# Plain pairs of the feed-forward part: transposes ahead of the up chunk's evict, two low parts between the younger group's transposes, no copy of the tile

### What is the reference?

```python
a, b = jnp.split(rms_norm(x, norm_ffn) @ w_gate_up, 2, axis=-1)   # 2048 -> 2 x 5632
return x + (jax.nn.silu(a) * b) @ w_down                          # 5632 -> 2048
```

### What was edited?

In a plain pair VectorE's order becomes: transposes of j-2 with one low part after each, their subtraction, the evict of b(j-1), two low parts, transposes of j-1 with two low parts after each, their subtraction, two low parts. Before, it was four low parts, the evict, the two sets of transposes with one low part after each, four low parts. ACT's calls move accordingly, with the silu of a(j) now ahead of the younger group's high part. In the two plain pairs of a layer that prepare operand sums, ACT no longer copies `tr` to `a_raw`; VectorE forms `a_raw` from the high and low parts. The down projection waits for one release of `tr` less.

```diff
@@ tensor
                     if groups == PART:
                         n.add("s")
-                        pe.wait_ge(tr_free, n.at("tr", 1))
+                        pe.wait_ge(tr_free, n.at("tr"))
@@ scalar
-            def copy_first():
-                act.wait_ge(tr_done, n.at("tr", 1))
-                act.activation(a_raw, tr[:, :, :], ACT.Copy).then_inc(a_copied, 1)
...
                             split(1)
                             silu_sums(j - 1)
-                            split(7)
-                            if j - 2 == j0 and groups == PART:
-                                copy_first()
+                            split(3)
                             op_plain(m_hi[:, kts((j - 2) % PART), :])
-                            split(4)
+                            split(8)
+                            silu_acc(j)
+                            split(2)
                             op_plain(m_hi[:, kts((j - 1) % PART), :])
-                            silu_acc(j)
-                            split(4)
+                            split(2)
@@ vector
-                def turn_inner(j, copied=False):
+                def turn_inner(j, after=1):
                     for part in range(QUADS):
                         turn(rows_of(inner_rows(j)), part)
-                        split(1)
-                    if copied:
-                        n.add("copied_a")
-                        dve.wait_ge(a_copied, n.at("copied_a"))
+                        split(after)
                     op_plain(kts(j % PART))
...
-                def operand_sums(to):
+                def operand_sums(to, hi, lo):
+                    dve.tensor_tensor(a_raw, hi[:, 0:4, :].bitcast(F32), lo[:, 0:4, :].bitcast(F32), ALU.add)
+                    dve.drain()
...
                         elif j == PAIRS[p][0]:
                             add_x(p - 1, NC - 1, 4, 0)
-                        else:
+                        elif j % 2:
                             split(4)
                             take_b(j - 1)
                         if j % 2:
                             seven_first_sums()
                             gate_pair(j)
                         else:
-                            turn_inner(j - 2, j - 2 == j0 and groups == PART)
-                            turn_inner(j - 1)
+                            turn_inner(j - 2)
+                            take_b(j - 1)
+                            split(2)
+                            turn_inner(j - 1, 2)
                             n.add(f"acc{FFN_ACC['a', j]}")
+                            split(1)
                             if j - 2 == j0 and groups == PART:
-                                split(2)
-                                operand_sums(m_sums)
-                                split(2)
-                            else:
-                                split(4)
+                                operand_sums(m_sums, m_hi, m_lo)
+                            split(1)
```

More of the change, by code:

```diff
@@ L238, in trunk @@
         stored, x_final = sem("stored"), sem("x_final")
-        t_ready, a_copied, s_sums = sem("t_ready"), sem("a_copied"), sem("s_sums")
+        t_ready, s_sums = sem("t_ready"), sem("s_sums")
         s_hi_ready, s_ready, first_copied = sem("s_hi_ready"), sem("s_ready"), sem("first_copied")
@@ L1619, in _ @@
                             split(4)
-                            dve.tensor_tensor(a_raw, h_hi[:, 0:4, :].bitcast(F32), h_lo[:, 0:4, :].bitcast(F32), ALU.add)
-                            dve.drain()
-                            operand_sums(h_sums)
+                            operand_sums(h_sums, h_hi, h_lo)
                             split(4)
```

### What does the profiler show before the change?

The page is one execution under the profiler, slowest core; times in us unless marked ns, Lnnn a source line. Parts: engine busy times, 40 slices in busy tenths (PEclk is TensorE's granted clock), DMA queues, the critical chain, the costliest instruction groups (busy, mean ns, idle before and its releaser), DMA issues.

```text
span 2726.6 us, 30388 instructions
## 1 busy us (share of the span) xinstructions
PE 2705.5 (99%) x11982; PEld 2227.7 (82%) x11982; DVE 2126.4 (78%) x2741; ACT 1339.8 (49%) x1599; POOL 119.7 (4%) x90
## 2 busy tenths in 40 slices
PE   9999999999999999999999999999999999999999
PEld 7888888888877878787888888888888778787877
DVE  7888566688788887888878885666888788878885
ACT  6555444444544545444454654444454444444443
POOL 0001000122000000000000010001210000000000
PEclk9999999999999999999999999999999999999999
DMA  9554555555555555456555545555555555455554
GB/s 368 193 199 154 188 196 200 198 187 213 187 201 186 200 183 201 186 200 224 194 185 187 197 148 188 205 207 189 184 202 185 202 184 202 178 201 193 201 194 142
DMA packets 77805, 533.77 MB, mean 196 GB/s; under 512 B 8896, under 2 KB 9152, under 8 KB 15072
## 3 DMA queue, kind: packets, MB, share of 16 engines
q1 hardware_dynamic: 74800, 523.67, 52.9%
q0 software_dynamic: 2288, 7.47, 1.0%
q10 hardware_dynamic: 576, 0.71, 0.1%
HBM read 529.72 MB, written 2.10 MB: 195 GB/s over the span
## 4 chain that ended last, share of the span: by engine, by line
PE 84%; DVE 11%; ACT 2%; DVEq 1%; issue 1%; DMA 0%; ACTq 0%; POOL 0%; SPq 0%
PE acc L388 25%; PE acc L390 25%; PE acc L389 25%; DVE tr L1082 5%; DVE w_lo L1003 4%; PE acc L429 1%; PE acc L427 1%; PE acc L428 1%; ACT w_hi L663 1%; PE tr L428 1%; PE tr L427 1%; PE tr L429 1%; PE acc L500 1%; DVEq L1076 1%; DVEq L1534 0%
## 5 line engine op out<-in xcount | busy, mean ns | idle before, releaser
L1003 DVE TENSOR_TENSOR w_lo<-raw,w_hi 128x1024 fp32r<-128x1024 f32 x927 | 1137.7, 1234 | 498.2 <-ACT w_hi L663 463.2
L663 ACT ACTIVATE w_hi<-raw 128x1024 fp32r<-128x1024 f32 x903 | 950.7, 1060 | 1073.2 <-PE acc L390 1053.0
L388 PE MATMUL acc<-w_hi,b_hi 128*128 128x512 f32 x1808 | 708.1, 392 | 8.4 <-DVE w_lo L1003 6.2
L388 PE MATMUL acc<-w_hi,a_hi 128*128 128x512 f32 x1800 | 704.9, 392 | 7.0 <-DVE w_lo L1003 5.9
L389 PE MATMUL acc<-w_lo,b_hi 128*128 128x512 f32 x1808 | 704.6, 390 | 0.0
L390 PE MATMUL acc<-w_hi,b_lo 128*128 128x512 f32 x1808 | 704.4, 390 | 0.0
L389 PE MATMUL acc<-w_lo,a_hi 128*128 128x512 f32 x1800 | 701.4, 390 | 0.0
L390 PE MATMUL acc<-w_hi,a_lo 128*128 128x512 f32 x1800 | 701.3, 390 | 0.0
L388 PEld LDWEIGHTS acc<-w_hi,b_hi 128*128 128x128 f32 x1808 | 339.6, 188 | 89.1 <-DVE w_lo L1003 12.3
L388 PEld LDWEIGHTS acc<-w_hi,a_hi 128*128 128x128 f32 x1800 | 338.1, 188 | 86.4 <-DVE w_lo L1003 12.4
L390 PEld LDWEIGHTS acc<-w_hi,b_lo 128*128 128x128 f32 x1808 | 339.6, 188 | 70.9
(11 more groups left out here) (218 smaller groups left out, 1587.2 us busy)
## 6 DMA issues: line engine op xcount, KB each, us to landing
raw<-weights SPq DMA_DIRECT2D x484, 1024.0 KB, 4.8
bias<-bias_in POOLq DMA_DIRECT2D x24, 256.0 KB, 4.6
raw<-weights SPq DMA_DIRECT2D x7, 512.0 KB, 8.8
y<-memT_in SPq DMA_DIRECT2D x14, 256.0 KB, 6.9
rows<-mem_in SPq DMA_DIRECT2D x1, 2048.0 KB, 16.4
x<-xT_in SPq DMA_DIRECT2D x1, 2048.0 KB, 20.8
x<-x_in SPq DMA_DIRECT2D x1, 2048.0 KB, 7.6
out<-x SPq DMA_DIRECT2D x3, 512.0 KB, 7.1
```

The lines of the kernel that those rows point to most:

```text
L388: pe.matmul(o, hi[:, kt + k, tok], wh, start=first and k == 0, stop=False)
L663: act.activation(w_hi[:, h % SPLIT_SLOTS, :], raw_half(r), ACT.Copy).then_inc(hi_ready, 1)
L1003: dve.tensor_tensor(w_lo[:, slot, :], src, w_hi[:, slot, :].bitcast(F32), ALU.subtract).then_inc(lo_ready, 1)
```

### How long did it take before?

| what | value |
| --- | --- |
| time, median of 3 runs | 2729.07 us (2728.48 to 2729.07) |
| profiled execution's own time | 2728.76 us |
| its span | 2726.6 us |
| TensorE matmul busy | 2705.5 us, 99%, 11982 instructions |
| VectorE busy | 2126.4 us, 78% |
| ACT busy | 1339.8 us, 49% |
| chain that ended last | PE 84%, DVE 11%, ACT 2% |
| granted TensorE clock | 1.00 |
| waits of TensorE for a low part (L388 on DVE w_lo L1003) | 12.1 us in 28 waits |

### What did the forecast say?

TensorE, busy for 99% of the span, was taken to bound the kernel, losing 25.6 us in plain pairs where VectorE falls behind. Sum: 2729.1 - 25.6 + 1 (what remains) = 2704.5 us, range 2701 to 2711.

### What happened to the run time?

Faster: a run takes 1.1% less time than it did.

| | before | after |
| --- | --- | --- |
| time, median | 2729.07 us (2728.48 to 2729.29, 4 runs) | 2700.20 us (2699.89 to 2700.45, 4 runs) |
| profiled execution's own time | 2728.76 us | 2700.45 us |
| its span | 2726.6 us | 2698.5 us |
| TensorE matmul busy | 2705.5 us | 2692.1 us |
| VectorE busy | 2126.4 us | 2129.4 us |

The ratio is 0.9894, with a 95% interval of 0.9877 to 0.9912: 28.9 us faster. No engine got noticeably less work: ACT makes four copies fewer at the same busy time, and VectorE even has 3 us more. Only waits are gone. The span is shorter by 28.1 us and not by 28.9, since the profiled execution of the kernel after ran 0.8 us later than that of before from its first 12 us on, ahead of everything the change touches.

The account below looks back on a forecast made before the run.

Parts of the forecast that it names:

- What bounds the kernel: Whole kernel: TensorE bounds it, busy for 99% of the span, at 0.227 us a matmul, 2.72 us a half.
- It just fits: First low part behind the up chunk's evict: ends at 740.9 us; TensorE needs it at 741.4 us.
- The slack: Low part: ends 2.3 us after its slot's release, needed after three halves, 8.2 us, leaving 5.8 us.
- about 9 us earlier: Older group's transposes: the change starts them about 9 us earlier, where VectorE waits for high parts.
- Transposes and low part need 3.1 us a half against 2.72 us, eight times: Behind the up chunk's evict: VectorE needs 1.83 + 1.23 = 3.1 us a half against TensorE's 2.72 us, eight times.
- At the end silu stands between ACT and its next high part: End of a plain pair: silu stands ahead of ACT's next high part; no separate size given.
- The sum added to VectorE: VectorE, after it catches up behind the evict: the added 1.2 us sum for the seven products fits too.
- the size of the loss in a pair: Plain pairs: TensorE loses 3.1 us with the copy (32.6 us of work in 35.7 us), 2.2 us without.
- the allowance of 0.1 us a pair: Plain pairs after the change: perhaps 0.1 us a pair of loss remains, 1 us in all.
- Slower: Subtraction and evict back to back make the next low part 4 us late; ten pairs lose 40 us: 2743 us, chance 0.02.

### Why the prediction had the mechanism right and the size too small

The forecast was 2704.5 us (2701 to 2711), the measurement 2700.2 us.

**Main cause of the 28.9 us.** A low part is what VectorE subtracts for each half of a weight unit, and TensorE can't start the half without it. In the kernel before, VectorE sat idle 0.4 to 1.6 us ahead of each low part at the head of a plain pair:

```profile
726.18 1.23 DVE L1003 TENSOR_TENSOR w_lo<-raw,w_hi 128x1024 fp32r<-128x1024 f32 x1 [1.44 <-ACT w_hi L663]
728.96 1.23 DVE L1003 TENSOR_TENSOR w_lo<-raw,w_hi 128x1024 fp32r<-128x1024 f32 x1 [1.55 <-ACT w_hi L663]
```

It then did the up chunk's evict and eight sets of transposes, with one low part behind each set, until its low parts came too late for TensorE, five times in a pair. Starting the older group's transposes in those idle times repairs this. With that move, two halves put between the younger group's high part and silu, and the operand sums three low parts later, the kernel took 2703.6 us against 2729.0 us, 25.4 us of the gain; six of the ten pairs lost nothing any more. How much of this hangs on silu's place is bounded below. Most of what is left is ACT's copy of the transposed tile: with the copy put back into the changed kernel it took 2702.9 us, 2.7 us more than without. The gain lies in the ten plain pairs and nowhere else.

**What bounds the kernel: right.** TensorE at 0.227 us a matmul, with losses only where a low part is late. In the kernel after, no low part is late.

**"It just fits": right, the margin in part by luck.** The forecast had the first low part behind the evict end at 740.9 us, 0.5 us ahead of TensorE's need at 741.4 us. In the trace of after, which runs 0.8 us later, it ended at 741.5 us, with the need at 742.0 us. Without the shift these are 740.7 and 741.2 us: both terms were 0.2 us too late, and the errors cancelled. The margin was tested by putting back the copy, which holds VectorE by 0.9 us there: the matmul that needs that low part then started 0.48 us late. The slack was put at 5.8 us; from 728.96 to 735.76 us less the 1.23 us of the low part it is 5.6 us. The forecast also says that the older group's transposes start "about 9 us earlier"; its own sum starts them at 723.2 us in place of 735.56, which is 12.3 us earlier, and so does the trace (724.10 us, with the shift). The sum stands.

**"Transposes and low part need 3.1 us a half against 2.72 us, eight times": true, but not what costs by itself.** With the early start and only one low part between the younger transposes the kernel took 2700.1 us, no more than with two. What costs is VectorE falling behind its pace by more, added up over the halves, than the slack of 5.6 us. The wider spacing would matter without the early start: put into the kernel before, together with silu's new place, it brought 19.5 us. The two gains overlap and don't add.

**"At the end silu stands between ACT and its next high part": borne out by the trace, its price not run by itself.** The last of the five late low parts in the kernel before, ACT and then VectorE:

```profile
761.52 1.03 ACT L726 ACTIVATE b_hi<-tr 128x1024 fp32r<-128x1024 f32 x1 [8.19 <-DVE tr L1082]
762.44 1.26 ACT L926 ACTIVATE rows<-acc,stats 128x512 f32<-128x512 f32 x2
763.88 3.91 ACT L663 ACTIVATE w_hi<-raw 128x1024 fp32r<-128x1024 f32 x4 [0.17 <-issue]
```

```profile
764.97 2.36 DVE L1003 TENSOR_TENSOR w_lo<-raw,w_hi 128x1024 fp32r<-128x1024 f32 x2 [1.09 <-ACT w_hi L663]
```

L926 is silu. VectorE waits 1.09 us for the high part behind it, and TensorE then loses 0.59 us at its matmul of 766.25 us and 0.11 us at the next, 0.7 us in each of the ten pairs. An estimate from these rows: with silu elsewhere the low part would have been in time, so up to 7 us of the 28.9 can be silu's place. Every run that moved the transposes moved silu away from the high part too, by two halves at least or ahead of it, so none separates the two. With the transposes early, silu two halves behind the younger high part or two halves ahead of it gave the same time (2700.1 and 2700.2 us).

**The sum added to VectorE: no cost.** The added 1.2 us sum fell into slack: with it, and the copy gone, the kernel before got faster by 3.7 us.

**The failed step: the size of the loss in a pair.** The forecast took "twelve halves, 32.6 us of work in 35.7 us: 3.1 us lost", and 2.2 us for a pair without the copy. Measured by matching the matmuls one by one, they lose 3.43 and 2.52 us, over 0.3 us more each. The stretch was begun at the wrong event and ended one matmul too soon. It began at 730.52, where ACT starts on the freed slot. TensorE's next half had begun 0.20 us before that, as the kernel before shows:

```profile
730.32 0.39 PE L388 MATMUL acc<-w_hi,a_hi 128*128 128x512 f32 x1
```

And it ended at the matmul that had waited, but the one behind it also comes late, 0.33 us after it in place of 0.23:

```profile
766.25 0.50 PE L388 MATMUL acc<-w_hi,a_hi 128*128 128x512 f32 x1 [0.43 <-DVE w_lo L1003]
766.58 0.39 PE L389 MATMUL acc<-w_lo,a_hi 128*128 128x512 f32 x1
766.82 0.40 PE L390 MATMUL acc<-w_hi,a_lo 128*128 128x512 f32 x1
```

So 766.58 - 730.32 = 36.26 us for 12 x 2.72 + 0.23 = 32.87 us of work: 3.4 us lost. Over ten pairs the forecast had 25.6 us lost where 28.9 us were, 3.3 us of the miss. The other 1 us is the allowance of 0.1 us a pair for what might remain; nothing remained. Together these are the miss of 4.3 us. The low end of the range, 2701 us, left room for a gain of 28 us, and the waits held 28.9.

**Slower: did not come about.** The forecast's way there was a low part 4 us late behind subtraction and evict. In the kernel after it is in time, and even with the copy back it was 0.48 us late.

**Reading busy time.** TensorE's waits listed by the profile were 12.1 us, and its busy time fell by 13.4 us while the kernel got 28.9 us faster. The Trainium skill, in Perfetto Trace Analysis, Identifying the Most-Contended Engine, says that matmul busy share is not a good measure of how near TensorE is to its limit. This trace agrees: the kernel before showed 99% busy, and 13.4 us of the loss stood in it as busy time, since a matmul's record of 0.39 us reaches 0.16 us past the 0.227 us at which the next could start, and so into a gap. The Trainium skill, in Perfetto Trace Analysis, Tensor Engine Instruction (MATMUL, LD_WEIGHTS), says that the reported end of a matmul is computed and not observed; here only distances between starts gave sums that closed.

### What carries over to other kernels?

Where a helper engine feeds a saturated one through a few slots, write down for each delivery its deadline (its start on pace plus the slack that the slots give) and look for the one that comes latest against it; a stretch in which the helper is slower than its consumer costs nothing as long as it stays inside. Place extra work where the helper waits anyway, ahead of a long piece, before thinning it out or taking work away. Take a loss from start to start of the same engine's instructions, across the whole disturbed stretch; a listed wait, or a stretch opened at another engine's event, is too small.

### What did the runs show of the hardware?

A TensorE that resumes after a late operand pays beyond the wait. The first matmul's record is longer (0.47 to 0.50 us, in place of 0.39) and the second starts 0.31 to 0.34 us behind the first, in place of 0.23, even where the profile lists no wait at all. With the wider spacing put into the kernel before, one such wait was left in each of the ten pairs, and they cost 1.1 us beyond the lateness that was forecast for the low parts. The length of the wait doesn't set it: the second came after 0.31 us behind a wait of 1.20 us and one of 0.29 us, and after 0.34 us behind one of 0.32 us. Why it differs is open.
